# A hybrid decoder layer on 8 cores: tile 1's later loads wait for other weights, and half of tile 0's modulation goes from VectorE to ScalarE

### Which function is being tuned?

```python
def hybrid_layer(x, c, w_ada, ..., w_out):
    ada = silu(c) @ w_ada + b_ada                       # one row for each sequence
    shift, scale, gate = split(ada, 3)
    h = rms_norm(x, norm_g) * (1 + scale) + shift       # the modulation
    z = h @ w_in                                        # [xl | gl | q | k | v | ga], 512 columns each
    xl = causal_depthwise_conv(xl, conv_w, conv_b)
    y_lru = rg_lru(xl, ...) * silu(gl)
    q, k = rms_norm(q, q_norm_g), rms_norm(k, k_norm_g) # by head
    y_att = moba_attention(q, k, v) * silu(ga)          # own block of 256 and the top 3 earlier ones
    return x + gate * (concat(y_lru, y_att) @ w_out)
```

### What does the change do?

There are three parts. The later loads of x for tile 1 (and what follows them on SyncE) wait until the k columns of w_in have landed, not the v columns. The steps `tr` (0, 2) and (0, 3), the modulation of the second half of tile 0's tokens, are done by ScalarE as four activations each, with the scale and the bias by partition. The order strings of all five engines are new; of the long strings only the beginnings are shown.

```diff
 PE_ORDER = (
-    "bbabbdcchchihccihhichcidhidiodoieopfefelkgpgekclphrbbfrigjdgoobd...
+    "bbabbdddcchchchihicihcchiihiodeifepeoofklggkepclphrbbfrigdjoogbd...
 ACT_ORDER = (
-    "aaaaaacbbbbbbbccmcdmegdmegdhifjfdhjbikeaafcgfmmcimeabhbjbghjibkm...
+    "aaaannccbcbbbbaabbmcdegddmeghiffjdmhbjikaefamcgfcmiaehmbjbbghjim...
 DVE_ORDER = (
-    "bcbcbbccaddddfgfgfbhgifhfghggfjjhfigihibhcchlmnlolumnokkjlufppgu...
+    "bcjbcbcbacddfgfgfhfghgfhgfbijgibhfhghhlmnlilcomnuokikculpfugpwdd...
 SP_ORDER = (
-    "afaaaaeccccababccceacdebfdebacadcccbe...
+    "aafcaceaaccabacbedbacecdceabcdeabcdae...
...
     act = [row("xl"), zqk, row("zv"), row("zg"), row("zx"), row("zl"), row("cv"), row("gr"), row("gi"), row("gx"),
-           [("sq", n, p) for n in range(NT) for p in range(2)], mt, qk]
-    dve = [ada, row("xl"), row("xn"), tr, ...
+           [("sq", n, p) for n in range(NT) for p in range(2)], mt, qk, tr[2:4]]
+    dve = [ada, row("xl"), row("xn"), tr[:2] + tr[4:], ...
...
     def ht_ready(w, n, pair):
         if n < NPE:
-            w.wait_ge(d_w, wn("tr", n, pair * 2))
-            w.wait_ge(d_w, wn("tr", n, pair * 2 + 1))
+            done = a_w if (n, pair) == (0, 1) else d_w
+            w.wait_ge(done, wn("tr", n, pair * 2))
+            w.wait_ge(done, wn("tr", n, pair * 2 + 1))
...
+            elif k == "tr":
+                w.wait_ge(d_par, "mod")
+                w.wait_ge(p_w, m)
+                for kk in range(4):
+                    kt = (i % 2) * 4 + kk
+                    o = e.activation(HT[:, 0, kt, 256:512], w16(st)[:, kk * 256:(kk + 1) * 256], AF.Identity,
+                                     bias=ADAF[:, kt, 0:1], scale=AMOD[:, kt, 0:1])
+                o.then_inc(a_w.sem, a_w.tick(m))
...
             if k == "xd":
-                w.wait_ge(ld_v[7], 0)
+                w.wait_ge(ld_wi[3], 0)
```

More of the change, by code:

```diff
@@ L81 @@
 PE_ORDER = (
[L82 to L91, removed]
@@ L92 @@
-ACT_ORDER = (
[L93 to L98, removed]
@@ L99 @@
-DVE_ORDER = (
[L100 to L106, removed]
+    "bbabbdddcchchchihicihcchiihiodeifepeoofklggkepclphrbbfrigdjoogbdboplfkcchcjrkoplhpcirphoohicfopdidhfioopkpglcipe"
@@ new lines @@
+    "hooqgiqpkgcqphpqloofgpieqcpqjoohqfooklpepeicpoojpchdphlookcpiqhoopicpcdphooiphcfpoophdidiooppcchpoiopkhogpieipop"
+    "moofpeqnppooqgploopqpoopqkpogploopfegpooeppocoojpphccppoohkifmppoolddoohpjiqplcncpkpooqpooihpqppooqhcipoopcpooph"
+    "fpoophdpoopfpooipcpoophikipoopldpioopgpmpoolqqnppooqkooppgooppgpoopepooeoppqqooppfqpoopgpoopqpojpoomklppoepoopep"
+    "oopfpoopjopnpolpoqpoopcpoophkopopgppooigpoogpgeppoocoopfppchoopcpoohhplopipofpkpooqooppcklpooqpiqpoohfcppjoophql"
+    "kpoopifipcidhpjooedcidhdkoeplepicdoohpqqpciocqfhoodpphcipqookphcdooipphgifplciehqoockpqidhqloqpfigooegpjpgpoopcl"
@@ new lines @@
+    "foohkpqpjpepieoodqoplkcchooppqqpooiphccipoochpdhphoopifcicpoohpfhpoopicokpohpilediiooklppmdgqnfpgpoogjpoopqgpool"
+    "eppeoopqpooepqpdoopckppoohmfpoopcqphioocnpcphdoopjichkooppqoohppiqplpooqooppidcoophpfpoocpifphoopcpoophiilpoopkg"
+    "ooippdempookplqppoonqpoopeqpooppopoopfopjpooplmpoopqpoopeoopkpgnpoopqppoofpoopjoopqppoopkpoopqpopooppopqlopoepoo"
+    "pgpoopoppooppopoopgpoopopoppooppoopqooppqpopooppoopopqppqqqqq")
+ACT_ORDER = (
+    "aaaannccbcbbbbaabbmcdegddmeghiffjdmhbjikaefamcgfcmiaehmbjbbghjimbkmmbemgacceghmmfibdjmfamhfjbkmiefmadbgmmaehidjm"
+    "dmmbmgbcihmbjmkmbbmcmmbeagmcmmcmbbmmhfmdmaemgdmmjlmfmmamimhjmfimkmedfmmmdbgammbbmhmejimmccgmibmblmmhjmmkmmbmmbmm"
+    "aemgmmmcemgmbmmhmmcimmfijmmalmmmmmmhfmfmjdmdmmkmemmmamfmmgmihmmdmmdmmjemmgmlmmamimbmmmhmjmfmfkmfmfdmmambegmbmmbm"
+    "mmimeghmmjmmbhmijmkmebmagmmihmmebcamdgcbjmcchadimjdbmckmbmabegcmmbmhmbcmfjegibmdambhjcmikmefadfmgmmfmbiemhmagdmd"
+    "mcmijhbjbmmkmmbbmbmcammegbbmmegmmbhmijdmchimmcjflakfemmfgmamfmdmimdmmmdmcmbhmmjmmbembmlbcmgmbmmhjmmimmkmmbcmmegm"
+    "bmemmgbmmmimhfjmmdcmmihjmmlkmdmmmmmmemgmmmimmmdmhmfmmjmlmemmgmmmmmmhjmmmmkmmdmmifmmmmmmmmfmmmmmmmmmmmmmmmm")
@@ new lines @@
+DVE_ORDER = (
+    "bcjbcbcbacddfgfgfhfghgfhgfbijgibhfhghhlmnlilcomnuokikculpfugpwddjqbjwhcrskbqcokddrupsbfgffocwugphjfwgjgqhrsqfrmh"
+    "ngsuoihmubnkhfcgolpivkhvbkcufgvqvjrukhsbljcvpfqvogrvseeulhlfjgbofguphfvhguqpcffgighrsfuqbjghrhmnsofgfhujgcihkhlt"
+    "umlnbvcivoukvbicpjvukipeelqqkrlsfuiogffgbhtcrpugshovffvhuvgiqgvrhfsfujgpqrmsgnojhufghmbnhohcuiktivvbupvkpclkuilv"
+    "qrvvqrjbksuvosjtlclupoeebucvgfhkukjjpqkikrqlsrfsgmnofjfgughbmnvocfhupvgvqrpfjsgiobvhcqjhhfgrsbclhfuogeeulibulphf"
+    "jgpucvqvhfrufsvgmnqgbuohfvgrusfhigcukhmhfgnlovpfuhbvgcvvhqrpbksjlcukqjorkifegsuvbehlcpulovfgfpuvvgqhqiifhfrgufjg"
+    "sgirhfshjfgmungbomhnfghoulhhjctkvbicpuqrkskvbokcuplqvleelviiuifgjtfvughffrjgshofupgvhgvvqphiuifqgrsrmhfngsujofgh"
+    "himnjohkujltvivpuqpqrvrlsuovtulkvsuvouvvpuqrpkulksqrsvuvvuvvvvv")
@@ L107 @@
 POOL_ORDER = (
-    "aaaafbcbecbcbbcbccabcadddghhbcgfgaaddgbachhbcbcddbgcbacdegbcghaghbcdagbdchgdbcbchdabcggdbbaccbcdbcbcgdadghgadghd"
-    "gbgcbhdcabgcdhbcbcdbgabcdgcbcdggdaghhdgadddggbhchadgadbcbcgbghdhbaccbcdabcgdgdbcdhghabcddggbcgdbcgadbcdbcgbchgah"
-    "bgcdadbcggdhgadhbcgbcdbcbcdbcbbcdacgbchhdggagdadgbgdcbcghbcdbcbhcdgbdgbccgbcdghhdgdgdgdhdghdggdgdgdg")
+    "aaaabbccbcbcbcbcafabdecdhgdhggbcaadbfgadhchbcbcdgbdcbgcagdbhcahbgcdadbgcdhabbcgechdbgcbcdbgcbagcdbcbgcdaghdagdhd"
+    "gbcabdgchbcdhgbcbdbcbdgggccbacddgahgdhgdaddagbhgcghdgbdcbabchdchgbcgabdcbacdghbcdhdggadbgcdgbcdgbcdbacbcbhdcghgg"
@@ L111 @@
+    "abcdadbgcgdadhgbhcbcdbcbbcgcdbgcbdbccgahdhaggadgdbgdcbcdgbhcbcbghdbcdbccbcggdhhddggddghggdhdgddgdggg")
 SP_ORDER = (
-    "afaaaaeccccababccceacdebfdebacadcccbeabdeacbbdacdceceadccdbbceccaedceccadeabcbcdebccadcabeababccddeeccadebccccde"
-    "facbdacecbbadedcecbaccaccbcdeacbbdedccedeccccdcdcedeeccdcdceecdccecdedd")
+    "aafcaceaaccabacbedbacecdceabcdeabcdaebcfcacbdbcecacccadedbeccdaecdcebccadcbedabecbcdceaaddbeabaecccbccadbcfdeeac"
+    "cbcdacbcabcebddcecdecaccbcabacdebdcceedcdceeccdcedcccecddceeccdceccdedd")
@@ L134, in rows @@
     act = [row("xl"), zqk, row("zv"), row("zg"), row("zx"), row("zl"), row("cv"), row("gr"), row("gi"), row("gx"),
-           [("sq", n, p) for n in range(NT) for p in range(2)], mt, qk]
-    dve = [ada, row("xl"), row("xn"), tr, [("mo", n, p) for n in range(NPE, NT) for p in range(2)], zqk, ss, bc, [("km", n, i) for n, i in q_ if i >= 4], row("zx"), row("zl"),
+           [("sq", n, p) for n in range(NT) for p in range(2)], mt, qk, tr[2:4]]
+    dve = [ada, row("xl"), row("xn"), tr[:2] + tr[4:], [("mo", n, p) for n in range(NPE, NT) for p in range(2)], zqk, ss, bc, [("km", n, i) for n, i in q_ if i >= 4], row("zx"), row("zl"),
            row("zg"), row("c2", cvd), row("c1", cvd), row("cv"), row("gi"), row("s1"), row("s2"), row("s3"), sel,
```

### Where does the old version spend its time?

One profiled execution on the slowest core, in us unless ns is written; L12 is line 12 of the kernel. 1 busy time (PEld: TensorE's weight loads), 2 busy tenths in 40 slices (PEclk: granted clock), 3 DMA queues, 4 the chain that ended last, 5 costly groups with the idle time before them and its releaser, 6 DMA issues.

```text
span 812.6 us, 20177 instructions; the slowest of 8 cores (804.5 to 812.6 us)
## 1 busy us (share of the span) xinstructions
PE 731.0 (90%) x6672; PEld 380.8 (47%) x6672; DVE 547.3 (67%) x1139; ACT 555.8 (68%) x733; POOL 357.6 (44%) x352
## 2 busy tenths in 40 slices
PE   0247988899999999999999999999999999999985
PEld 0223444444455555555545544445554555555442
DVE  1125676888888877766466878887888677753344
ACT  2112565765767879888978866677777678878970
POOL 7107344753683446431316476745661465212110
PEclk9969999999999999999999999999999999999998
DMA  8999956155144603334133153453115211130313
GB/s 177 177 211 167 158 73 117 20 131 134 28 95 115 154 28 73 102 92 105 58 72 69 41 157 102 124 125 123 48 39 153 77 57 38 37 105 6 115 39 128
DMA packets 68167, 78.56 MB, mean 97 GB/s; under 512 B 45921, under 2 KB 52193, under 8 KB 68066
## 3 DMA queue, kind: packets, MB, share of 16 engines
q1 hardware_dynamic: 58178, 62.06, 28.5%
q0 software_dynamic: 9888, 15.21, 12.9%
HBM read 65.18 MB, written 16.78 MB: 101 GB/s over the span
## 4 chain that ended last, share of the span: by engine, by line
PE 75%; DMA 10%; ACT 4%; issue 4%; DVE 3%; POOL 2%; SPq 1%; ACTq 0%; DVEq 0%; POOLq 0%
PE W L397 24%; PE W L528 12%; PE W L420 11%; PE S L488 8%; PE OB L515 8%; DMA WI<-w_in 6%; PE S L494 4%; ACT PT L624 2%; DMA X<-x 2%; PE W L431 2%; PE W L444 2%; PE W L439 1%; DMA out<-X 1%; PE W L426 1%; PE W L410 1%
## 5 line engine op out<-in xcount | busy, mean ns | idle before, releaser
L397 PE MATMUL W<-HT,WI 128*128 128x512 bf16 x1024 | 246.2, 386 | 13.5 <-DMA WI<-w_in 10.4
L624 ACT ACTIVATE PT<-S 128x1024 bf16<-128x1024 f32 x224 | 222.4, 1022 | 44.2 <-PE S L494 24.6
L906 POOL TENSOR_TENSOR PT<-PT,CB 128x512 bf16<-128x512 bf16 x64 | 81.7, 1277 | 199.3 <-ACT PT L620 199.3
L894 POOL TENSOR_TENSOR RSC<-SM 128x8 bf16<-128x8 f32 x64 | 112.3, 1756 | 100.4 <-DVE SM L693 92.8
L397 PEld LDWEIGHTS W<-HT,WI 128*128 128x128 bf16 x1024 | 95.5, 99 | 123.0 <-issue 27.6
L515 PEld LDWEIGHTS OB<-KV,PT 128*128 128x128 bf16 x2176 | 90.5, 97 | 57.9 <-issue 33.9
L515 PE MATMUL OB<-KV,PT 128*128 128x65 bf16 x2176 | 109.1, 194 | 4.5 <-ACT PT L624 2.7
L420 PE MATMUL W<-WI,HT 128*128 128x512 bf16 x480 | 112.6, 379 | 0.1
L488 PE MATMUL S<-QR,KV 64*128 64x256 bf16 (+1 forms) x1152 | 102.4, 266 | 5.5 <-ACT PT L624 5.1
L688 DVE COPY TMP<-W 128x512 f32<-128x512 f32 x64 | 43.8, 688 | 43.7 <-ACT SQ L555 40.3
L528 PE MATMUL W<-WO,YL 128*128 128x512 bf16 x256 | 66.6, 383 | 3.2 <-DMA YA<-Y 2.6
(11 more groups left out here) (115 smaller groups left out, 1011.6 us busy)
## 6 DMA issues: line engine op xcount, KB each, us to landing
X<-x SPq DMA_DIRECT2D x63, 512.0 KB, 4.6
out<-X SPq DMA_DIRECT2D x32, 512.0 KB, 3.2
WI<-w_in POOLq DMA_DIRECT2D x5, 1024.0 KB, 59.0
KV<-w_ada POOLq DMA_DIRECT2D x8, 512.0 KB, 23.1
KV<-w_ada POOLq DMA_DIRECT2D x2, 1024.0 KB, 58.9
WO<-w_out POOLq DMA_DIRECT2D x1, 2048.0 KB, 21.8
WI<-w_in POOLq DMA_DIRECT2D x8, 128.0 KB, 33.4
YA<-Y SPq DMA_TRANSPOSE x64, 3.5
```

The source lines that it names most:

```text
L397: o = e.matmul(wb(st)[:, :], WI[:, kt, ft * 128:(ft + 1) * 128], HT[:, n % 2, kt, :], start=(kt == 0), stop=(kt == 7))
L624: e.activation(PT[:, g % 2, :], S[g % 2][:, :], AF.Exp).then_inc(a_ex.sem, a_ex.tick(g))
L894: e.tensor_tensor(RSC[:, c:c + 8], sm(S_SSQS + c, S_SSQS + c + 8), bcast(sm(S_NHALF), [[0, 8]]), ALU.pow).then_inc(g_rsc.sem, g_rsc.tick(( ...
L906: e.tensor_tensor(p, p, bcast(TRI, [[0, 2], [0, 2], [1, 128]]), ALU.mult).then_inc(g_tri.sem, g_tri.tick(H))
```

### How long did it take before?

| | before |
|---|---|
| time, median of 3 | 813.94 us |
| profiled execution, slowest core | span 812.6 us |
| spans of the 8 cores | 804.5 to 812.6 us |
| TensorE busy | 731.0 us (90%), 6672 matmuls |
| ScalarE, VectorE, GpSimd busy | 68%, 67%, 44% |
| TensorE busy from 50 to 60 us | 3.93 of 10 us, granted clock 0.50 |
| TensorE busy from 200 to 700 us | 492.3 of 500 us |
| mean share of the 16 DMA engines busy | over 1.0 from 10 to 92 us, 0.26 to 0.42 from 140 to 700 us |

### What was predicted before the run?

The weight queue was taken to set the pace at the start, with TensorE nearly always busy behind it. Three terms summed to 10.5 us, of which 6.5 us was taken, from 813.9 to 807.4 us, range 801.5 to 812.5.

### What happened to the run time?

Run time went up by 4.6%.

The changed kernel takes 852.18 us (median of 4 runs) against 813.67 us for the kernel before: a ratio of 1.046, with a 95% interval of 1.0427 to 1.0493. It is slower by 38.5 us, where 6.5 us less had been forecast. The ratio leaves out the one run of each kernel that was far slower than its others (912.6 and 930.7 us); the medians hold it. The profiled execution has a span of 847.9 us on its slowest core.

A forecast was written before the change was run, and what follows sets the result against it.

The forecast's parts named there:

- What is gained at the start should reach the end.: Behind the start TensorE is nearly always busy, so the start's gain should reach the end; 6.5 us off was taken.
- The strongest way to a slower time: x collides with the q columns, tile 1 gets x late, new orders make TensorE wait in several places: 817 us.
- The weight loads: At the start, x loads and gate row no longer compete with the k columns of w_in, landing 4 us earlier, near 52 us.
- The two zv groups: Two further zv groups, 16 matmuls, move into TensorE's idle stretch of 10.39 us; later such a pair costs 3.61 us.
- the half speed: First 16 zk matmuls ran at half speed; the slow stretch now falls on zv, inside the wait, worth up to 2.9 us.
- saves about 1 us that ends in the wait: ScalarE's half of the modulation at the start saves about 1 us, which ends in the wait.
- the three terms of the start: Two further zv groups in the idle stretch, k columns 4 us earlier, slow stretch on zv; sum 10.5 us.

### Why was the prediction wrong?

The main cause of the measured outcome is the new order of the steps behind the first 140 us. Put alone into the kernel before, with its own start, its loads of x and all of the modulation on VectorE, it took 849.2 us against 812.2, which is 37 us slower and nearly the whole of the 38.5 us of the change.

- **"What is gained at the start should reach the end."** This was the step that failed. I took the first 100 us from the trace and treated the remaining 700 as given, though the diff replaced all five order strings from end to end. TensorE was busy for 492.3 of the 500 us from 200 to 700 us before, and I read that as a stage that passes a gain on. It also says that the old order left almost nothing to win there and much to lose. With the new orders TensorE was busy in the same stretch for 475.6 us (core 4 in both kernels, whose traces hold every matmul record). The loss builds up evenly, from 7.8 us at the 17th of the 64 heads to 34.4 at the 61st.
- **The strongest way to a slower time, 817 us.** I named x colliding with the q columns, tile 1 getting its x late, and a few new waits, and priced them together at 3 us over the time before. The price was too low by 35 us. Even the new start alone, with the old order behind it, cost 6.3 us (818.5 against 812.2), twice that, and no run shows what share of it the collision or the late x had.
- **How the orders lose.** Every engine takes its steps strictly in the order of its list, and so does SyncE, which starts the transposes. With the new order behind the old start, at one place near 490 us a transpose of `HN` stood behind three transposes of `Y`, VectorE stood 3.9 us behind that transpose and then worked 5.0 us on two modulation steps. A head's product, ready for 5.7 us, came after them, and TensorE waited 4.35 us and then ran at the lower clock level, eight matmuls in 3.62 us and not 1.89. In the old order the same transpose stood ahead of those of `Y`, went off 0.5 us after its input was ready and not 5.2 us, and VectorE waited 0.15 us there. Of the 31.0 us that TensorE was idle from 136 to 780 us in the changed kernel, VectorE was busy in 27.3 us; before it was 9.6 of 15.0 us. VectorE was busy for 72 and 74% of that stretch as a whole. The Trainium skill, "Perfetto Trace Analysis", section Tensor Engine Instruction (MATMUL, LD_WEIGHTS), says that ScalarE, VectorE and GpSimd work strictly first in, first out; the trace agrees, as the product ran at 497.9 us though its input was ready at 492.2.
- **How much of it VectorE's list explains.** With some 44 us of VectorE's work left out (most of the modulation of tiles 2 to 7 and of the final add), the kernel with the old orders gained 2.8 us, and the one with the new orders behind the old start gained 10.6 to 11.7 us. So about 8 to 9 of the 37 us went when VectorE had less to do. That much is shown; it isn't parted into steps that got their turn sooner and a modulated `HT` that was ready sooner. How the remaining 28 to 29 us divide over TensorE's own list, the waits of VectorE for its inputs, the clock and the queue of transposes is not shown. The lists of TensorE, ScalarE, VectorE and GpSimd can't be exchanged one at a time to find out, as their steps wait on each other in the order of the whole set and would lock; SyncE's could be, and wasn't tried.
- **The weight loads: right.** "The k columns land 4 us earlier": they landed 40.8 us after their issue and not 45.8, 5 us earlier, and over the eight cores 40.1 to 41.4 us and not 43.8 to 45.8. In the new orders with x loaded as before they took 43.6 to 46.3 us, so it is the later x that did it. The Trainium skill, "Trainium Kernel Development and Optimization", section Key Constraints, says that transfers of all queues run on the same 16 DMA engines and interleave; the traces agree, with those 5 us for keeping x out of the way.
- **The two zv groups and the half speed: right in kind, worth nothing in the end.** I had let TensorE be busy from 43 us on, move two more zv groups (24 zv matmuls and not 8) into the wait, and start zk at 52 us. The 24 zv matmuls did fill the wait and take over the slow stretch, and the first 16 zk matmuls then took 3.61 us and not 6.47. TensorE was idle 4.4 us less by 62 us. But zk began only 0.3 us sooner, as the three zv groups could start no earlier than 47.9 us, behind ScalarE's modulation, and then took 7.3 us. From 62 to 136 us this was given back: TensorE was idle 4.8 us more. Its waits for the steps of the norm chain (square, sum, power, broadcast, product) account for about half of that, as they grew from 4.7 to 6.9 us on core 4. On the slowest core the granted clock was 0.57 from 66 to 78 us, where it had been 1.00; four of the eight cores had such a stretch (0.57 to 0.86), four had none.
- **The modulation on ScalarE "saves about 1 us that ends in the wait": right in that it is worth nothing by itself, wrong in its sign.** Alone, with the old orders, it made 812.5 of 812.2 us. But it was slower and not faster: on core 4 VectorE by itself had all of this modulation done in 5.4 us (39.2 to 44.6), and the two engines needed 6.5 us (41.5 to 48.0), as ScalarE began its half only when VectorE had done its own (44.2 us) and took 3.8 us for what takes VectorE 2.6. With the new orders and all of it on VectorE, the three zv began at 46.3 us on that core, 5.9 us after the modulation began; with ScalarE's half it was 48.2 us, 6.7 us after. So this part of the change took some 0.8 us from the gain at the start (an estimate from these two traces).
- **The range, 801.5 to 812.5 us, and 0.02 for slower by over 2%.** They held only what could happen to the three terms of the start. For a change that replaces the order of 3,000 steps, the bound on the slow side should have come from the idle time that the old order had pressed out: TensorE idle for 16.5 of 644 us in the middle is a figure that another order need not reach.

### What carries over to other kernels?

When a kernel runs fixed lists of steps on engines that take them in order, a new list can be the largest part of the change, as it was here. Price it by how little idle time the old list leaves, and try it apart from the code, as was done here (812.5 us for the code with the old lists, 851.4 us for the lists with the old code). To find a place where it loses, go back from a wait of TensorE to the engine that released it and look at what that engine did since its input was ready. A long step that itself waits on a queue, here the modulation behind a DMA transpose, looks better placed in a list behind short steps that free a buffer of TensorE. The old order had its transpose placed early and no wait there; moving this one step alone was not tried.

### What did the runs show of the hardware?

- The granted clock fell at the same wait on all cores. With the old start and the new rest, every core had a wait of 4.06 to 4.35 us there and a stretch of 3.4 to 6.9 us at half clock that began between 1.6 us before the wait's end and 1.2 us after it. With VectorE's work cut, which made that wait 0.57 us long on the slowest core and at most 0.85 us on the others, no core had one there. On the slowest core the wait of 4.35 us thus cost 1.7 us more in the eight matmuls behind it (3.62 us and not 1.89).
- SyncE was taken up for 1.2 us by a DMA transpose that it started (median of 88 in the changed kernel; 4.07 us for three in a row), so the order of the transposes in its list sets when the next can start.
- The profile's clock row can't be read ahead of the first change that it records. In the changed kernel it says 1.00 for 40 to 50 us, yet the weight loads of the zv matmuls follow each other 0.43 us apart until 52.2 us and 0.21 us apart after that, which is the lower level of the clock (1.2 of 2.4 GHz) and then the upper one.
- A modulation of 128x256 values out of PSUM took VectorE 0.33 us each (8 in 2.63 us) and ScalarE 0.47 us (8 in 3.75 us). ScalarE's half ended at 47.27 us, and zv, which waits for it, began at 47.9 us.
